# Another order of the attention products and head statistics in a two-block layer kernel

## The diff under test

It changes the order of `PV` and the banks of its last two entries, moves `moments(0)` and `moments(1)` ahead of `attended(2)`, and sets the count that `turn_o` waits for to 3 for block 0 (before 2) and 4 for block 1 (as before).

```diff
-        PV = ((0, 0, 4), (0, 1, 5), (1, 0, 6), (1, 1, 7))
+        PV = ((0, 0, 4), (1, 0, 5), (0, 1, 0), (1, 1, 1))
...
             attended(0)
             attended(1)
             divide(3)
+            moments(0)
+            moments(1)
             attended(2)
             lower_out(0, 0, 0, v3(ps[:, 0, :], 4))
-            moments(0)
             attended(3)
-            for h in range(1, M_HEADS):
-                moments(h)
+            moments(2)
+            moments(3)
...
             def turn_o(b):
-                pe.wait_ge(sig("o_ready"), 2 + 2 * b)
+                pe.wait_ge(sig("o_ready"), 3 + b)
```

## What the kernel has to compute

```python
# _mla_attention, per query block of 128 tokens
pr = jax.nn.softmax(s, axis=-1)
attn_out = jnp.einsum('bhqk,bkhv->bhqv', pr, v)      # 8 heads x 64
# mLSTM: num / den per head, then a norm over each head
h = num / den[..., None]
mu = jnp.mean(hm, axis=-1, keepdims=True)
var = jnp.mean(jnp.square(hm - mu), axis=-1, keepdims=True)
hm = (hm - mu) * lax.rsqrt(var + EPS) * mh_norm_g
ml_out = (hm + ml_skip * xc) * jax.nn.silu(z)
x = x + jnp.concatenate([attn_out, ml_out], axis=-1) @ w_o
```

## Where the time went without the edit

| | before |
|---|---|
| median of 3 runs | 659.72 us (659.64 to 661.79) |
| profiled execution | 659.64 us, its span 657.9 us |
| busy | PE 622.4 us (95%), DVE 380.0 (58%), ACT 281.4 (43%), POOL 47.8 (7%) |
| chain that ended last | PE 61%, DMA 16%, DVE 13%, ACT 5% of the span |
| DMA | 174.82 MB, mean 266 GB/s |

### Its profile

The page is one execution under the profiler, slowest core; times in us unless marked ns, Lnnn a source line. Parts: engine busy times, 40 slices in busy tenths (PEclk is TensorE's granted clock), DMA queues, the critical chain, the costliest instruction groups (busy, mean ns, idle before and its releaser), DMA issues.

```text
span 657.9 us, 11057 instructions
## 1 busy us (share of the span) xinstructions
PE 622.4 (95%) x4316; PEld 473.9 (72%) x4316; DVE 380.0 (58%) x669; ACT 281.4 (43%) x446; POOL 47.8 (7%) x75
## 2 busy tenths in 40 slices
PE   8999999999999999999999999999999987769995
PEld 6999998889999999997699797644444442324365
DVE  5596867588777667756889474532233320203286
ACT  6773376575555555556793931311111010000183
POOL 3000000300000000001010860000000000000010
PEclk9999999999999999999999999999999996889998
DMA  8943543767655555500933697999899999999941
GB/s 326 374 151 129 183 129 107 274 201 238 228 181 179 179 178 179 181 1 8 385 137 129 257 358 279 363 430 426 358 431 426 427 425 427 426 427 427 422 178 65
DMA packets 52957, 174.82 MB, mean 266 GB/s; under 512 B 4790, under 2 KB 29490, under 8 KB 45874
## 3 DMA queue, kind: packets, MB, share of 16 engines
q1 hardware_dynamic: 52240, 172.54, 68.1%
q10 hardware_dynamic: 674, 1.69, 0.7%
HBM read 173.17 MB, written 1.05 MB: 265 GB/s over the span
## 4 chain that ended last, share of the span: by engine, by line
PE 61%; DMA 16%; DVE 13%; ACT 5%; SPq 3%; issue 3%; ACTq 0%; POOLq 0%; POOL 0%; DVEq 0%
PE ps L1972 13%; PE ps L1974 12%; PE ps L1973 12%; DMA hh<-in_w_moe_dram 7%; DMA W<-in_w_moe_dram 6%; PE ps L2573 6%; PE ps L2557 3%; PE ps L2628 3%; SPq L563 3%; PE ps L2240 2%; PE ps L2579 2%; DMA W<-in_w_in_dram 2%; PE ps L2353 1%; DVE arena L1430 1%; DMA arena<-in_conv_ffn_dram 1%
## 5 line engine op out<-in xcount | busy, mean ns | idle before, releaser
L1972 PE MATMUL ps<-hT_high,w_up_parts 128*128 128x256 f32 x320 | 90.8, 284 | 0.0
L1973 PE MATMUL ps<-hT_low,w_up_parts 128*128 128x256 f32 x320 | 90.5, 283 | 0.0
L1974 PE MATMUL ps<-hT_high,w_up_parts 128*128 128x256 f32 x320 | 90.5, 283 | 0.0
L1407 DVE TENSOR_TENSOR w_up_parts<-W,w_up_parts 128x1024 fp32r<-128x1024 f32 x44 | 52.4, 1222 | 22.8 <-ACT w_up_parts L883 22.8
L1972 PEld LDWEIGHTS ps<-hT_high,w_up_parts 128*128 128x128 f32 x320 | 61.4, 192 | 0.5
L1973 PEld LDWEIGHTS ps<-hT_low,w_up_parts 128*128 128x128 f32 x320 | 61.4, 192 | 0.4
L1974 PEld LDWEIGHTS ps<-hT_high,w_up_parts 128*128 128x128 f32 x320 | 61.4, 192 | 0.0
L1093 ACT ACTIVATE sg<-ps 128x256 f32<-128x256 f32 x9 | 3.5, 385 | 125.4 <-PE ps L2573 125.4
L2573 PE MATMUL ps<-W,junk 128*32 128x512 f32 x368 | 47.9, 650 | 7.3 <-DMA W<-in_w_moe_dram 7.3
L883 ACT CAST w_up_parts<-W 128x1024 fp32r<-128x1024 f32 x44 | 44.5, 1048 | 20.5 <-PE ps L1974 20.5
L1972 PE MATMUL ps<-h_high,dense_high 128*128 128x256 f32 x160 | 45.8, 286 | 0.4 <-DVE dense_low L1282 0.4
(11 more groups left out here) (500 smaller groups left out, 1364.1 us busy)
## 6 DMA issues: line engine op xcount, KB each, us to landing
W<-in_w_moe_dram SPq DMA_DIRECT2D x22, 2048.0 KB, 21.3
arena<-in_w_moe_dram SPq DMA_DIRECT2D x14, 2048.0 KB, 30.3
W<-in_w_up_dram SPq DMA_DIRECT2D x22, 1024.0 KB, 8.1
W<-in_w_in_dram SPq DMA_DIRECT2D x7, 2048.0 KB, 10.4
W<-in_w_down_dram SPq DMA_DIRECT2D x11, 1024.0 KB, 5.0
spare<-in_w_moe_dram SPq DMA_DIRECT2D x4, 2048.0 KB, 16.2
hh<-in_w_moe_dram SPq DMA_DIRECT2D x4, 2048.0 KB, 33.2
W<-in_w_out_dram SPq DMA_DIRECT2D x2, 2048.0 KB, 8.9
```

The source lines that it names most:

```text
L1407: dve.tensor_tensor(w_up_hl[1][:, c], U[q][:, :, g, i * P:(i + 1) * P], w_up_hl[0][:, c].bitcast(F32), ALU.subtract).then_inc(sig("up_low" ...
L1972: pe.matmul(o, lhs[0], rhs[0], start=first, stop=False, skip_group_check=True)
L1973: pe.matmul(o, lhs[0], rhs[1], start=False, stop=False, skip_group_check=True)
L1974: return pe.matmul(o, lhs[1], rhs[0], start=False, stop=last_k, skip_group_check=True)
```

## A guess before measuring

The prediction took TensorE to bound the kernel around the change. A new gap of 3.1 us less a wait of 1.0 us gave net 2.1 us: 661.8 us, range 660.0 to 663.4, with slower at 0.22.

## Timing with the edit

Run time went up by 0.77%.

The changed kernel takes 665.22 us (median of 5 runs, 664.97 to 665.83) against 659.8 us (659.64 to 661.79): ratio 1.0077, 95% interval 1.0061 to 1.0092. It is 5.4 us slower. The profiled execution took 664.9 us, its span 663.2 us.

What follows compares the result with a forecast made beforehand.

Steps and rivals of the forecast that it cites:

- a gap of 3.1 us at TensorE: Before the transposes of token block 0, which had begun at 388.57 us: a new idle time of about 3.1 us.
- the chain from 384 to 417 us: Around the change, the chain of waits was said to run almost wholly through TensorE, whose only listed wait was 1.0 us.
- the sum: Fourth `divide` ends near 388.9 us; two `moments` of 1.08 us each and an `attended` of 0.64 us end near 391.7.
- the 1.0 us wait for the second split: TensorE's wait for the second half-block of the output product, 1.0 us before the change, was forecast to go away.
- VectorE has less left to do: After the transposes' gap, VectorE has two `moments` left, not three, so TensorE's later 1.0 us wait goes away.
- the refill of the expert weights: Issued at 468.88 us when TensorE releases a buffer, it moves with TensorE; the stream then sets the pace to 617 us.
- Moving transfers: Transfers that move could absorb the delay, giving 659.7 us.
- its granted clock is 1.00: TensorE's clock around the change, 384 to 417 us, stated as 1.00.
- the strongest adverse case: The 1.0 us wait is not won back and TensorE's gap is 3.3 us or more: about 663.2 us.

## Review

### Why the prediction was wrong

The prediction was a small rise to 661.8 us (660.0 to 663.4), from a gap of 3.1 us at TensorE less a wait of 1.0 us that goes away. Measured were 665.22 us.

- **The main cause of the result is a TensorE gap that cost twice: by its own length, and by the half clock after it.** In the changed kernel TensorE idles 2.99 us before the transposes of token block 0, and its granted clock is then 0.52 and 0.50 (against 1.00 before) in the stretches from 391.7 to 398.6 us. With twelve idle products put into that gap and all else unchanged, the clock stayed at 1.00 and the kernel took 661.87 us (ratio 1.0026) instead of 665.22 (ratio 1.0077): 0.51%, about 3.4 us, belong to the clock. The ratios are against the kernel before as timed beside each, 659.8 us for the changed kernel and 660.27 us for the others.
- **That TensorE sets the pace around the change: right by its waits, but the chain was misread.** The prediction has the chain from 384 to 417 us run almost wholly through TensorE. In the trace of the kernel before it lies on ScalarE and VectorE from 389.2 to 397.9 us, 8.7 of these 33 us. TensorE was busy beside it and waited only for its end, 1.0 us, so the sum did not suffer.
- **That a gap opens, where, and how long: right.** The sum put 3.1 us between the third attention product and the transposes; the trace shows 2.99. With the order and the count alone, moments in their old place, the gap was 0.8 us and the kernel took 661.14 us (ratio 1.0012). With the moments alone moved, there was no such gap and it took 659.84 us (ratio 0.9992). So neither half makes more than about 0.9 us; only together do they put two moments of 1.08 us each between TensorE and what it waits for.
- **That the 1.0 us wait for the second split goes away: right.** It is not among the waits of the changed kernel. The reason given, that VectorE has less left to do, is borne out: with the moments alone moved that wait is gone too, and with the order alone it stays.
- **That the delay reaches the end through the refill of the expert weights: right.** That transfer is issued 5.11 us later in the changed kernel (473.99 against 468.88), 1.91 us later with the filled gap, 1.10 with the order alone, and 0.45 earlier with the moments alone. The medians moved by 5.4, 1.6, 0.9 and -0.4 us. Moving transfers absorbed nothing that can be seen.
- **The step that failed:** "its granted clock is 1.00" was read from the kernel before and then taken for the work after a gap that the kernel before did not have there. All records behind the gap were summed at their old durations. At half clock the transposes took 1.11 us, the last attention product 3.31 and the first six records of the output product 2.63; with the gap filled they took 0.66, 1.73 and 1.44. The difference is 3.2 us, the same 3.20 us by which the weights' refill moved between these two kernels. The gap less the old wait gives 3.0 - 1.0 = 2.0 us, and 2.0 + 3.2 = 5.2 us is close to the 5.4 measured.
- **The range** ended at 663.4 us because the strongest adverse case counted only a longer gap and a wait that is not won back. Neither occurred; the case that did was not among those weighed.

The trace of the kernel before held such a case further on, where TensorE waits for expert weights. Sixteen products of one form took 1.92 us behind a wait of 0.93 us and 3.23 us behind one of 2.96 us, with the clock at 0.50 (two lines of the timeline, one by stretch):

```profile
575.70 1.92 PE L2573 MATMUL ps<-W,junk 128*32 128x512 f32 x16 [0.93 <-DMA W<-in_w_moe_dram]
580.58 3.23 PE L2573 MATMUL ps<-arena,junk 128*32 128x512 f32 x16 [2.96 <-DMA arena<-in_w_moe_dram]
582.00:584.00 2.00, 2.00 (x13) 0.34 (x6) 0.00 (x0) 0.14 (x1) 0.00 (x0) 0.50 1.04 442
```

But such a wait did not always cost the clock. In the kernel with the filled gap, one of 2.92 us in this later stage left it at 1.00, and sixteen products of the same size at 1.92 us:

```profile
592.80 1.92 PE L2630 MATMUL ps<-arena,sg 128*32 128x512 f32 x16 [2.92 <-DMA arena<-in_w_moe_dram]
592.80:594.70 1.90, 1.90 (x16) 0.42 (x16) 0.00 (x0) 0.00 (x0) 0.00 (x0) 1.00 1.07 444
```

So the price of such a stretch could be read beforehand, and that the clock would fall here could only be given a chance.

The Trainium skill, page "TensorE: Matmul & The Clock Gate", Part 1 (The HAM clock gate), says that the throttled clock is the default state and that activity releases it. The trace of the changed kernel agrees: 1.00 to the end of the gap, 0.50 behind it, and 0.99 again from 398.6 us, after TensorE had been busy without a pause since 391.79.

### What to carry to other kernels

If a change lets TensorE idle for some microseconds where it was busy before, durations from the old trace cannot be summed for what follows: add the cost of a stretch at half clock as a case of its own, with a price and a chance; the price can be read where the old trace has longer waits. Before an operation is moved ahead in one engine's stream, look at who waits for the one that it overtakes; two moves that cost little alone (0.9 and -0.4 us here) cost 5.4 us once one put work ahead of what the other had made a condition. If the gap can't be avoided, idle products in it can hold the clock: here they gave back 3.4 of 5.4 us.

### What the hardware showed that was not expected

- A gap of 1.94 us was enough in one execution: with one `moments` ahead instead of two, the granted clock was already 0.50 from 390.2 us, while TensorE was idle, and 0.98 again from 397.0. In the changed kernel, where TensorE stopped at the same time (388.8 us), it was still 1.00 from 391.5 to 391.8. Waits of 0.8 and 1.0 us in the same stage left it at 1.00, and so did the wait of 2.92 us in the later stage, shown above. The length of a gap alone did not decide whether, and when, the clock fell.
- The price hardly depended on the gap in the two executions that have a trace: the slow records cost 3.0 us after 1.94 us of idling and 3.2 us after 2.99 us.
- TensorE's busy time over the span was 622.4 us before and 623.5 us after, 95% and 94%: the slow stretch counts as busy (3.60 of 3.60 us from 395.0 to 398.6). The Trainium skill, page "Perfetto Trace Analysis", Identifying the Most-Contended Engine, warns that matmul busy share is a poor measure of the distance to peak, because matmuls are pipelined; these rows agree that it is a poor measure, but for another reason, the clock.
